# Expert loop of a two-block model: rows gathered in quarters, turned by VectorE

## The diff under test

Each row is read as four quarter rows of 1 KB. Four gathers fill a slot; in piece b, partition 32a + j holds quarter a of the slot's row 32b + j. The indices come from the row table by four small products with a matrix that repeats 32 rows four times, times 4, plus the partition's quarter. VectorE then turns 32x32 blocks straight from the gathered tile into the tile that the up products read, in two halves; the transposes on TensorE and the copies from PSUM are gone. The activation turn of s-1 moves from behind the up products of s to their middle, where TensorE also waits for the second half of the turned rows.

```diff
+            pe.wait_ge(routed, 4)
+            for b in range(4):
+                mm = pe.matmul(PIECES_PS[:, b, :], REPEAT[:, b, :], GOFF, start=True, stop=True)
+            mm.then_inc(ranked, 1)
...
+            dve.tensor_copy(REPEAT.rearrange("p b (a j) -> p b a j", a=4),
+                            ident[:, :].rearrange("p (b j) -> p b j", b=4).unsqueeze(2).to_broadcast([P, 4, 4, 32]))
...
-            dve.tensor_scalar(GIDXS, GOFF, -1.0, None, ALU.add).then_inc(table_ready, 1)
+            dve.tensor_scalar(GOFF, GOFF, -1.0, None, ALU.add).then_inc(routed, 1)
...
+            dve.wait_ge(ranked, 7)
+            dve.tensor_scalar(PIECE_IDXS, PIECES_PS, 4.0, QUARTER, ALU.mult, ALU.add).then_inc(table_ready, 1)
...
             def gather(s):
-                pool.indirect_dma_start(XG[:, s % 2, :], None, hn_rows, bass.IndirectOffsetOnAxis(GIDXS[:, ORDER[s]:ORDER[s] + 1], 0),
-                                        bounds_check=S - 1, oob_is_err=False).then_inc(gathered[s % 2], 16)
+                for b in range(4):
+                    pool.indirect_dma_start(XG[:, s % 2, b, :], None, hn_rows.rearrange("r (a c) -> (r a) c", a=4),
+                                            bass.IndirectOffsetOnAxis(PIECE_IDXS[:, b, ORDER[s]:ORDER[s] + 1], 0),
+                                            bounds_check=4 * S - 1, oob_is_err=False).then_inc(gathered[s % 2], 16)
...
                 if s + 2 < MOE_SLOTS:
-                    pool.wait_ge(moe_xt, s + 1)
+                    pool.wait_ge(moe_xc, 2 * s + 2)
                     gather(s + 2)
...
-            def turn(s):
-                pe.wait_ge(gathered[s % 2], 16 * (s // 2) + 16)
-                if s >= 1:
-                    pe.wait_ge(moe_xc, 2 * s)
-                rows_ = XG[:, s % 2, :].rearrange("p (c k) -> p k c", k=KC)
-                for k in range(KC):
-                    mm = pe.transpose(PS[k // 4][:, (k % 4) * P:(k % 4 + 1) * P], rows_[:, k, :], ident)
-                mm.then_inc(moe_xt, 1)
...
-                pe.wait_ge(moe_xc, 2 * s + 2)
+                pe.wait_ge(moe_xc, 2 * s + 1)
...
                 for k in range(KC):
+                    if k == KC // 2:
+                        pe.wait_ge(moe_xc, 2 * s + 2)
+                        if s >= 1:
+                            turn_act(s - 1)
...
-            pe.wait_ge(table_ready, 1)
-            turn(0)
             for s in range(MOE_SLOTS):
                 up(s)
-                if s >= 1:
-                    turn_act(s - 1)
-                if s + 1 < MOE_SLOTS:
-                    turn(s + 1)
                 if s >= 1:
                     down(s - 1)
...
             def take_rows(s):
-                dve.wait_ge(moe_xt, s + 1)
+                dve.wait_ge(gathered[s % 2], 64 * (s // 2) + 64)
+                pieces = XG[:, s % 2, :, :].rearrange("p b (i k) -> p k b i", k=KC)
                 for hf in range(2):
-                    dve.tensor_copy(XT[:, s % 2, 4 * hf:4 * hf + 4, :], PS[hf][:, :].rearrange("p (k n) -> p k n", n=P)).then_inc(moe_xc, 1)
+                    ks = slice(4 * hf, 4 * hf + 4)
+                    dve.transpose(XT[:, s % 2, ks, :].rearrange("p k (b j) -> p k b j", b=4), pieces[:, ks, :, :]).then_inc(moe_xc, 1)
```

More of the change, by code:

```diff
@@ L233, in build @@
         y_shared, Y_SHARED = var_rstd, 2
-        moe_xt, moe_xc, moe_sg, moe_yb, moe_sum, moe_back = (
-            sem("moe_xt"), sem("moe_xc"), sem("moe_sg"), sem("moe_yb"), sem("moe_sum"), sem("moe_back"))
+        moe_xc, moe_sg, moe_yb, moe_sum, moe_back = (
+            sem("moe_xc"), sem("moe_sg"), sem("moe_yb"), sem("moe_sum"), sem("moe_back"))
         gathered, y_written, u_loaded, d_loaded, u_chosen, d_chosen = (
@@ L1941, in build @@
         IOTA_TMP = at_route(2704, P)
-        NOTFIRST, GPAD, YPAD, WPAD = (at_route(2832 + j, 1) for j in range(4))
+        NOTFIRST, GPAD, YPAD, WPAD, QUARTER, LEADS = (at_route(2832 + j, 1) for j in range(6))
         YPADS, GOFF, YOFF = (at_route(2840 + MOE_SLOTS * j, MOE_SLOTS) for j in range(3))
         WOFF, WEMPTY = at_route(2912, OVERFLOW), at_route(2928, OVERFLOW)
-        GIDXS, YIDXS = (at_route(2944 + MOE_SLOTS * j, MOE_SLOTS).bitcast(U32) for j in range(2))
+        YIDXS = at_route(2968, MOE_SLOTS).bitcast(U32)
+        PIECE_IDXS = ar(20480, 4, MOE_SLOTS).bitcast(U32)
+        REPEAT = ar(19968, 4, P)
         WIDXS = at_route(2992, OVERFLOW).bitcast(U32)
@@ L1948, in build @@
         LAST_PS = PS[4][:, 500:501]
+        PIECES_PS = PS[6][:, 128:128 + 4 * MOE_SLOTS].rearrange("p (b s) -> p b s", b=4)
         HNT = ar(12288, NT, D)
@@ L2027, in router_dve @@
                 dve.tensor_scalar(ENTRY[:, NT * k:NT * k + NT], TOKID, float(S * k + 1), None, ALU.add)
-            dve.tensor_scalar(GPAD, NOTFIRST, 4096.0, 1.0, ALU.mult, ALU.add)
+            dve.tensor_copy(REPEAT.rearrange("p b (a j) -> p b a j", a=4),
+                            ident[:, :].rearrange("p (b j) -> p b j", b=4).unsqueeze(2).to_broadcast([P, 4, 4, 32]))
+            own(dve.tensor_scalar(QUARTER, TOKID[:, 0:1], 31.5, None, ALU.is_gt))
+            for q in (2, 3):
+                own(dve.tensor_scalar(LEADS, TOKID[:, 0:1], 32.0 * q - 0.5, None, ALU.is_gt))
+                own(dve.tensor_tensor(QUARTER, QUARTER, LEADS, ALU.add))
+            own(dve.scalar_tensor_tensor(LEADS, QUARTER, -32.0, TOKID[:, 0:1], ALU.mult, ALU.add))
+            own(dve.tensor_scalar(LEADS, LEADS, 1.0, None, ALU.min))
+            dve.tensor_scalar(GPAD, LEADS, 4096.0, 1.0, ALU.mult, ALU.add)
             dve.tensor_scalar(WPAD, NOTFIRST, 8192.0, None, ALU.mult)
@@ L2099, in router_dve @@
             dve.scalar_tensor_tensor(LAST_ROW, made[:, last], -1.0, YOFF[:, last], ALU.add, ALU.add).then_inc(routed, 1)
+            dve.wait_ge(ranked, 7)
+            dve.tensor_scalar(PIECE_IDXS, PIECES_PS, 4.0, QUARTER, ALU.mult, ALU.add).then_inc(table_ready, 1)
             own(dve.tensor_scalar(LOWER_HALF, TOKID[:, 0:1], HROWS - 0.5, None, ALU.is_gt))
-            dve.wait_ge(ranked, 6)
             dve.tensor_scalar(WEMPTY, chosen, float(NE) - 0.5, WPAD, ALU.is_gt, ALU.mult)
@@ L2104, in router_dve @@
             dve.scalar_tensor_tensor(WIDXS, WOFF, TOKID[:, 0:1], WEMPTY, ALU.add, ALU.add).then_inc(table_ready, 1)
-            dve.wait_ge(ranked, 7)
+            dve.wait_ge(ranked, 8)
             dve.scalar_tensor_tensor(YLAST, LAST_PS, 2.0, LOWER_HALF, ALU.mult, ALU.add).then_inc(table_ready, 1)
-        XG = ar(0, 2, D)
+        XG = ar(0, 2, 4, D // 4)
         XT = ar(2048, 2, KC, P)
@@ L2187, in moe_pool @@
         def moe_pool(pool):
-            pool.memset(XG[:, :, :], 0.0).then_inc(filled, 1)
+            pool.memset(XG[:, :, :, :], 0.0).then_inc(filled, 1)
             pool.wait_ge(hnt_copied, 2 * NT)
@@ L2296, in moe_pe @@
             stay_busy_pe(pe, 7, BUSY_GATHER)
-            pe.wait_ge(routed, 4)
+            pe.wait_ge(routed, 5)
             for x in range(2):
```

## The computation

```python
combine = jnp.sum(jax.nn.one_hot(expert_id, N_EXPERTS, dtype=jnp.float32) * top_w[..., None], axis=1)
for grp in range(N_GROUPS):
    sl = slice(grp * EXPERTS_PER_GROUP, (grp + 1) * EXPERTS_PER_GROUP)
    hg = jnp.einsum("td,edf->tef", ht, w_gate[sl])      # 1024 -> 256 per expert
    hu = jnp.einsum("td,edf->tef", ht, w_up[sl])
    act = jax.nn.silu(hg) * hu * combine[:, sl, None]
    y = y + jnp.einsum("tef,efd->td", act, w_down[sl])  # 256 -> 1024
```

## Baseline

| | |
|---|---|
| time, median of 3 runs | 2686.23 us (2686.07 to 2686.24) |
| span of the profiled execution | 2689.4 us |
| PE, PEld busy | 96%, 67% of the span |
| DVE, ACT, POOL busy | 55%, 26%, 33% |
| expert loop (first row turn to last down products) | 762.6 to 1061.1 us |
| TensorE transpose of rows (line 2237) | 192 times, 276 ns each |
| VectorE copy of turned rows (line 2364) | 48 times, 686 ns each |
| gather on GpSimd (line 2196) | 24 times, 1012 ns each, a median 13.5 us to landing |

### Its profile

One profiled execution on the slowest core, in us unless ns is written; L12 is line 12 of the kernel. 1 busy time (PEld: TensorE's weight loads), 2 busy tenths in 40 slices (PEclk: granted clock), 3 DMA queues, 4 the chain that ended last, 5 costly groups with the idle time before them and its releaser, 6 DMA issues.

```text
span 2689.4 us, 31756 instructions
## 1 busy us (share of the span) xinstructions
PE 2584.1 (96%) x12660; PEld 1805.2 (67%) x12660; DVE 1484.2 (55%) x2239; ACT 695.7 (26%) x1485; POOL 883.7 (33%) x736
## 2 busy tenths in 40 slices
PE   7999988999979998999999999999999999999999
PEld 4555538444443333567888788888578887888888
DVE  5546784699721121456545777752366345787741
ACT  2233553111301111434342212210234342221201
POOL 1000004322123333142446244455143445354362
PEclk8999999999989999899999999999999999999999
DMA  7221031799679996311112222222221112122221
GB/s 276 79 94 48 1 125 34 254 368 369 235 295 403 377 374 267 138 66 61 63 64 93 91 67 93 75 87 73 86 94 63 63 63 94 63 94 94 70 86 48
DMA packets 175838, 369.12 MB, mean 137 GB/s; under 512 B 16390, under 2 KB 101540, under 8 KB 162217
## 3 DMA queue, kind: packets, MB, share of 16 engines
q1 hardware_dynamic: 141216, 274.74, 28.6%
q0 software_dynamic: 32864, 87.89, 9.0%
q10 hardware_dynamic: 1613, 4.47, 0.4%
HBM read 404.41 MB, written 16.55 MB: 157 GB/s over the span
## 4 chain that ended last, share of the span: by engine, by line
PE 78%; DVE 11%; DMA 7%; issue 2%; ACT 1%; SPq 0%; POOL 0%; DVEq 0%; ACTq 0%; POOLq 0%
PE PSALL L3379 29%; PE PSALL L706 9%; PE PSALL L2674 7%; PE PSALL L3653 7%; PE PSALL L2256 4%; DVE AR L419 4%; PE PSALL L2781 3%; DMA AR<-in_w_up 2%; DMA W<-in_w_up 2%; PE PSALL L2832 1%; PE PSALL L1676 1%; DMA AR<-in_w_ada 1%; PE PSALL L2292 1%; PE PSALL L1161 1%; PE PSALL L722 1%
## 5 line engine op out<-in xcount | busy, mean ns | idle before, releaser
L3379 PE MATMUL PSALL<-AR,W 128*128 128x256 f32 x1376 | 313.9, 379 | 1.1 <-ACT SQ L3464 1.1
L3379 PEld LDWEIGHTS PSALL<-AR,W 128*128 128x128 f32 x1376 | 261.2, 190 | 37.3 <-issue 1.9
L706 PE MATMUL PSALL<-HN,W 128*128 128x512 f32 x512 | 226.5, 596 | 0.0
L706 PEld LDWEIGHTS PSALL<-HN,W 128*128 128x128 f32 x512 | 95.6, 190 | 126.1 <-issue 125.8
L3379 PE MATMUL PSALL<-HN,W 128*128 128x256 f32 x672 | 158.7, 379 | 0.0
L3379 PEld LDWEIGHTS PSALL<-HN,W 128*128 128x128 f32 x672 | 127.7, 190 | 18.2 <-issue 1.0
L2369 DVE COPY AR<-PSALL 128x256 f32<-128x256 f32 (+1 forms) x24 | 10.1, 419 | 224.2 <-PE PSALL L2269 220.4
L3339 POOL TENSOR_TENSOR AR<-W 128x512 f32<-128x512 f32 (+1 forms) x46 | 50.1, 1088 | 240.4 <-PE PSALL L3379 187.3
L419 DVE SCALAR_TENSOR_TENSOR AR<-AR,CACT 128x512 f32<-128x512 f32 x161 | 121.0, 752 | 10.0 <-DMA AR<-in_w_ada 2.2
L3344 POOL TENSOR_TENSOR W<-W 128x512 f32<-128x512 f32 (+2 forms) x74 | 123.8, 1674 | 0.0
L3379 PE MATMUL PSALL<-AR 128*128 128x256 f32 x528 | 119.1, 379 | 0.0
(11 more groups left out here) (734 smaller groups left out, 5137.9 us busy)
## 6 DMA issues: line engine op xcount, KB each, us to landing
W<-in_w_up SPq DMA_DIRECT2D x60, 1024.0 KB, 13.3
AR<-in_w_ada POOLq DMA_DIRECT2D x48, 1024.0 KB, 8.4
W<-in_w_in SPq DMA_DIRECT2D x22, 2048.0 KB
W<-in_w_down SPq DMA_DIRECT2D x16, 1408.0 KB, 8.4
W<-in_w_gate SPq DMA_DIRECT2D x16, 1024.0 KB, 10.2
W<-in_w_down SPq DMA_DIRECT2D x16, 1024.0 KB, 12.1
AR<-in_w_gate SPq DMA_DIRECT2D x16, 1024.0 KB, 8.9
AR<-in_w_up SPq DMA_DIRECT2D x16, 1024.0 KB, 11.3
```

The source lines that it names most:

```text
L706: mm = pe.matmul(o, l, r, start=(i == 0), stop=(i == len(products) - 1))
L3379: mm = pe.matmul(o, w[:, j, :], moving[:, j, :], start=(fresh and j == 0), stop=(j == n - 1), skip_group_check=True)
```

## Forecast, written ahead of the run

The prediction took the expert loop as bound by DMA (97% busy) and TensorE (98%) at once. A gain of about 3 us and costs of about 3 us cancel, giving 2687 us, with a range of 2675 to 2704.

## Timing with the edit

Change in run time: +0.32%.

The changed kernel took 2699.19 us (median of 8 runs, 2693.47 to 2703.99), the kernel before 2687.59 us beside it (8 runs, 2683.42 to 2696.54). The ratio on record is 1.0032, with a 95% interval of 1.0017 to 1.0047: slower by some 8.6 us. The two medians lie further apart, by 11.6 us (1.0043), which is within that interval; what follows goes by the ratio. The profiled execution has a span of 2699.5 us.

The account below looks back on a forecast made before the run.

Parts of the forecast that it names:

- strongest way to be slower: Before the up products: pieces issued 3.9 us later land late, slots stall 1 to 3 us, and the time is 2702 us.
- The gain from the row turn: Expert loop's repeating chain: 0.90 us row turn leaves, 0.44 us activation turn enters; 0.46 us a cycle gained, about 3 us.
- The activation turn in the path to the next loads: Within the up products, ahead of the loads' issue: a second activation turn enters the repeating chain, costing 0.44 us a cycle.
- The start: Loop start: the last piece's issue 3.9 us later and a small product cost about 4.5 us, nearly all given back.
- The packets of the quarter rows: Software queue in the loop: gathers' packets grow fourfold, by 8,064, each costing a tenth of 61 ns, 3 us in all.
- The give-back: Ahead of the first two up products: the turns and the bubble return nearly all of the start's 4.5 us.

## Review

### Why the time fell into the range, and what the prediction had wrong

It said 2687 us, no change, in a range of 2675 to 2704, since gains and costs of about 3 us each cancel. The measured time was 2699.19 us, 0.32% above the kernel before (0.17 to 0.47%): inside the range, but on its slow side, 12 us from the point and 3 us from the 2702 us that the prediction put on its strongest way to be slower. The sum itself did not hold. Its gain did not show, and the four gathers cost more than twice what they were charged.

**The main cause.** Each slot's rows now come by four gathers in place of one. GpSimd takes 1.0 us and 0.3 us of issue for each, also where nearly all rows are skipped. With a single gather of whole rows a slot, in another order than the products need, and all else of the change left in, the kernel took 1.0006 times the time before (0.9998 to 1.0015); as changed, 1.0032 (1.0017 to 1.0047). So the four gathers cost about 7 us (0.0026 of 2688). With one gather of whole rows and three behind it that skip nearly all rows, it was 1.0028 (1.0013 to 1.0043): about 6 us (0.0022) come with issuing four gathers and waiting for the last, and the smaller pieces themselves add nothing that these intervals show.

**The gain from the row turn: limited for the right reason, and still too large.** The prediction said that the row turn's 0.9 us in each of 24 slots leaves the chain only in part, since the weight loads bind as well, and put the gain at 3 us. After the change TensorE waits 33.6 us for weights in the loop in place of 13.6, and with single gathers of whole rows 31.8: the 21 us of removed turns became waiting. That kernel, the relief without the four gathers, took 1.0006 times the time before, so no gain is seen. The loads of a slot are issued when the up products two slots earlier are done; from the start of one slot's up products to that issue at the end of the next slot's it was 18.90 us before and is 18.58 after, where no pass is slow. What the relief is worth with four gathers is not shown: a kernel with products of no use added behind the down products, and the activation turn in its old place, took 1.0070, but its slots are longer than before even without waits (12.83 us against 11.79).

**The activation turn in the path to the next loads: in the trace, its price not measured.** The prediction charged 0.44 us a cycle for it, and the chain of the change does pass through it twice where it passed once. With the turn put back behind the up products the kernel took 1.0041 (1.0026 to 1.0056), no better than the change; but TensorE then idles 0.63 us behind each turn, so that the same path is 18.68 us long, as long as in the change.

**The start: a step that failed.** The prediction charged about 4.5 us for the later last piece and had nearly all given back by the second slot. The last piece was issued at 764.37 us where the one gather had been issued at 758.23, which is 6.1 us, and the first up products started 2.83 us later. To that came something not in the sum: TensorE sat idle for 4.62 us and then worked at half its clock at first, granted 0.70 in the 5 us from 768 on, so that the first up products took 8.55 us in place of 7.09. The second slot's end was still 2.1 us late, and the third slot's weights are asked for at the end of the first slot's up products, which was 4.3 us late. Its own up products began 7.2 us late, in the kernel with single gathers of whole rows 3.6 us late: about half of it is the gathers'. The give-back was counted at the wrong slot. In a loop whose DMA engines are 93 to 101% busy from 812 to 1012 us, this is time that they lose: in the first 50 us they were 0.70 busy, where it was 0.76 before, 0.77 with single gathers and 0.71 with three skipping ones; 0.06 of 50 us are 3 us, an estimate. With whole rows in the first two slots alone the kernel took 1.0021 (1.0010 to 1.0033); this speaks for the start as a part of the cost, but does not settle how large a part.

**The packets of the quarter rows: the size came out by luck.** The prediction counted 8,064 packets more in the loop, took a tenth of a mean packet's time for each, and got 3 us. The software queue had 13,781 packets in place of 12,672, only 1,109 more, and its share times the stretch is 51.0 us (17.1% of 298) against 48.1 (16.7% of 288), 2.9 us more. The count was seven times too high and the time for each as much too low. Over the whole kernel the queue's count grew by 1,152, which is 16 for each of the 72 added gathers. The Trainium skill says in DMA: Bandwidth & Descriptors, section "SWDGE vs HWDGE vs iDMA", that on this path a packet holds several descriptors, preferably up to 4096 B; the trace agrees, since quarter rows did not multiply the packets.

**Pieces that land late and stall the slots: the right side, by another way.** The prediction's way to a slower kernel was a last piece that lands 14.0 us after a later issue, with TensorE waiting for it in slot after slot. Each piece landed a median 7.4 us and at most 13.6 us after its issue. In the eleven slots behind the first three for which the trace tells it, the last piece landed a median 13.3 us after the first one's issue, about when a whole gather had landed before (14.0). VectorE did wait for pieces, 15.7 us in seven places from 774 us on, but TensorE waited for turned rows at the first slot only.

**What stays open.** How the four gathers delay the slots behind the first few is not shown. It isn't that GpSimd comes late to the overflow slots' weights: it issues the first of them 0.81 us after the up products that free their buffers, before and after the change alike, except for the third slot's (1.12 us). Slow passes have a part in the profile of the change: the delay grows by 2.0 to 3.1 us at each of slots 4, 13, 16 and 21 (counted from 0), whose up products begin at about half the clock and take 9.37 us in place of 7.67, and shrinks a little behind them. Seven slots are slow in that profile, one before, two with single gathers of whole rows, five with three skipping ones. But the clock does not tell these kernels apart: at a mean granted clock of 0.981 or 0.982 over the whole program the change took 2698.39 to 2701.36 us in four executions, and with single gathers 2689.06 to 2694.64 in six. So the slow passes go with the waits and add to them, and their share in the 7 us is not settled.

### What to carry to other kernels

In this loop, with the DMA engines and TensorE both near their bounds, the time went by when the loads are issued and not by the busy time of one engine: ask which load hangs on the end of the first delayed step, and count the delay there, not where the next step has caught up. An indirect DMA has a price per issue, here 1.0 us and 0.3 us of issue, that did not fall with the rows it moves, so four gathers of quarter rows were dearer than one gather of rows, with the bytes the same and the packets hardly more. And where a piece of work is put back to test a cause, measure the length of a slot without waits as well: an order that looks like the old one can hold a gap that the old one had filled.

### What the runs showed of the hardware that was not expected

- A gather whose rows are nearly all skipped held GpSimd for 1009 ns, as long as one that moves them (1012 ns).
- The transpose on VectorE of a 128x512 float32 half took 1.09 us, where the plain copy out of PSUM had taken 0.69; TensorE waited for it at the first slot only.
- Gathers of 1 KB pieces added 16 packets for each added gather and none for the pieces: besides 16 packets of 4 B, a gather of 128 quarter rows shows 32 of at most 4096 B (576 packets in all for the first twelve), a gather of 128 whole rows 128 (432 for the first three).
- The clock after a wait did not follow from the wait alone: ahead of 940.77 us TensorE had been idle for 2.52 us, the first 16 passes of the up products took 5.35 us, and the clock granted in the 5 us from 940.8 was 0.66; ahead of 902.39 it had been idle for 3.03 us, they took 3.65, and the clock was 1.00.
